# Second attention: inverse roots as exp(-0.5 ln x) on ScalarE, keys and queries rounded by VectorE

### Which function is being tuned?

```python
def forgetting_attention(q, k, v, log_f):          # 8 heads of 64, 16 meta tokens + 1024
    ...
    s = jnp.einsum('bqhd,bkhd->bhqk', qb, kb, preferred_element_type=jnp.float32) * scale
    decay = cum[:, :, lo:hi, None] - cum[:, :, None, :hi]
    s = jnp.where(causal, s + decay, NEG_INF)
    p = jax.nn.softmax(s, axis=-1)
    outs.append(jnp.einsum('bhqk,bkhd->bqhd', p.astype(vb.dtype), vb))
def head_rms_norm(y, n_groups, g):
    ...
    y = yf * lax.rsqrt(jnp.mean(yf * yf, axis=-1, keepdims=True) + EPS_2)
    return (y.reshape(b, l, c) * g).astype(y.dtype)
...
h = h + jnp.einsum('ble,ed->bld', y, w_out[layer])
```

### What was edited?

ScalarE takes Ln where it took Sqrt, and two units later one Exp with scale -0.5, which gives the inverse root; VectorE's four reciprocals go. VectorE makes `KH2` and `QH2` of pairs 1 to 3 itself, just ahead of its subtractions, and takes over the waits that stood before the copy; those of pair 0 stay on ScalarE.

```diff
-                nc.scalar.activation(KH2[:], K2[:, c, :], ACT.Copy).then_inc(kq_hi, 1)
...
-                nc.scalar.activation(QH2[:], Q2[:, c, :], ACT.Copy).then_inc(kq_hi, 1)
...
             def roots(c):
                 act.wait_ge(hn_kept, 4 * (c + 1))
-                nc.scalar.activation(K2[:, c, 0:S], K2[:, c, 0:S], ACT.Sqrt).then_inc(hn_root, 1)
+                nc.scalar.activation(K2[:, c, 0:S], K2[:, c, 0:S], ACT.Ln).then_inc(hn_root, 1)
+
+            def inverse_roots(c):
+                act.wait_ge(hn_root, 4 + c + 1)
+                nc.scalar.activation(K2[:, c, 0:S], K2[:, c, 0:S], ACT.Exp, scale=-0.5).then_inc(hn_inv, 1)
...
-                if s == 3 and c + 1 < PAIRS:
-                    keys_hi(c + 1)
-                if s == 4 and c + 1 < PAIRS:
-                    queries_hi(c + 1)
                 if s == 6 and c >= 1:
                     roots(c - 1)
+                if s == 8 and c >= 1:
+                    inverse_roots(c - 1)
...
             roots(PAIRS - 1)
+            inverse_roots(PAIRS - 1)
             heads_hi(PAIRS - 1)
...
             def keys_lo(c):
+                if c >= 1:
+                    dve.wait_ge(ext_in[(c - 1) % 2], 96 * ((c - 1) // 2 + 1))
+                    for e in range(2):
+                        dve.wait_ge(slot_in[e], 80 * c)
+                    v.tensor_copy(KH2[:], K2[:, c, :]).then_inc(kq_hi, 1)
                 dve.wait_ge(kq_hi, 2 * c + 1)
...
             def queries_lo(c):
+                if c >= 1:
+                    v.tensor_copy(QH2[:], Q2[:, c, :]).then_inc(kq_hi, 1)
                 dve.wait_ge(kq_hi, 2 * c + 2)
...
-            def inverse(c, q):
-
-                dve.wait_ge(hn_root, 4 + c + 1)
-                s = slice(q * 2 * P, (q + 1) * 2 * P)
-                v.reciprocal(K2[:, c, s], K2[:, c, s]).then_inc(hn_inv, 1)
-
             def scaled(c):
-                dve.wait_ge(hn_inv, 4 * (c + 1))
+                dve.wait_ge(hn_inv, c + 1)
...
-                if 7 <= s < 11 and c >= 1:
-                    inverse(c - 1, s - 7)
...
-            for q in range(4):
-                inverse(PAIRS - 1, q)
             scaled(PAIRS - 1)
```

More of the change, by code:

```diff
@@ L2314, in _, with keys_hi, queries_hi @@
                 value_taken(n)
[L2316 to L2322, removed]
-                nc.scalar.activation(KH2[:], K2[:, c, :], ACT.Copy).then_inc(kq_hi, 1)
-            def queries_hi(c):
-                if c == 0:
-                    act.wait_ge(evacuated, USE[C_IN2 + I_Q] + 1)
-                nc.scalar.activation(QH2[:], Q2[:, c, :], ACT.Copy).then_inc(kq_hi, 1)
+            def keys_hi():
+                wait_freed(act, (IN2, 20, 1))
+                nc.scalar.activation(KH2[:], K2[:, 0, :], ACT.Copy).then_inc(kq_hi, 1)
+            def queries_hi():
+                act.wait_ge(evacuated, USE[C_IN2 + I_Q] + 1)
+                nc.scalar.activation(QH2[:], Q2[:, 0, :], ACT.Copy).then_inc(kq_hi, 1)
             def max_hi(h):
@@ L2367, in conv_hi @@
                 nc.scalar.activation(CVH[:, c, :], CU[:, c, META:], ACT.Copy).then_inc(cv_hi, 1)
-            keys_hi(0)
-            queries_hi(0)
+            keys_hi()
+            queries_hi()
             act.wait_ge(rows_left, 1)
```

### What does the profiler show before the change?

The page is one execution under the profiler, slowest core; times in us unless marked ns, Lnnn a source line. Parts: engine busy times, 40 slices in busy tenths (PEclk is TensorE's granted clock), DMA queues, the critical chain, the costliest instruction groups (busy, mean ns, idle before and its releaser), DMA issues.

```text
span 2016.8 us, 24991 instructions
## 1 busy us (share of the span) xinstructions
PE 1944.6 (96%) x9204; PEld 1561.3 (77%) x9204; DVE 1297.8 (64%) x1858; ACT 729.4 (36%) x1221; POOL 1135.8 (56%) x936
## 2 busy tenths in 40 slices
PE   8999999999999999989999989999999999999997
PEld 7787877788777788778887555687788887888885
DVE  5127653679998997351674676467544447777778
ACT  4002553342236452330211554324322324545542
POOL 3222114559988996535443100127777778988884
PEclk9999999999999999999999999999999999999999
DMA  5332116545555554548425442345656668675652
GB/s 194 134 120 81 43 43 237 186 168 195 170 177 167 167 185 150 173 141 253 164 86 133 106 89 53 144 151 164 219 198 225 230 199 306 221 269 205 214 194 99
DMA packets 104504, 335.43 MB, mean 166 GB/s; under 512 B 12672, under 2 KB 12928, under 8 KB 103616
## 3 DMA queue, kind: packets, MB, share of 16 engines
q1 hardware_dynamic: 55616, 192.74, 29.3%
q0 software_dynamic: 30384, 106.44, 15.6%
q10 hardware_dynamic: 18384, 34.66, 4.7%
HBM read 272.75 MB, written 46.20 MB: 158 GB/s over the span
## 4 chain that ended last, share of the span: by engine, by line
POOL 40%; issue 34%; PE 15%; DMA 6%; DVE 3%; ACT 1%; POOLq 0%; ACTq 0%; SPq 0%; DVEq 0%
PE PS L1262 13%; POOL WL L979 13%; DMA WH<-weights 5%; POOL VSL L1198 4%; POOL RBM L1042 3%; POOL WL L1193 2%; POOL SQH L1042 2%; POOL WSL L1097 2%; POOL WH L965 2%; POOL XR L1097 2%; POOL WL L1060 1%; POOL VS L1182 1%; POOL VS L1190 1%; POOL WL L1069 1%; POOL VS L1185 1%
## 5 line engine op out<-in xcount | busy, mean ns | idle before, releaser
L1262 PE MATMUL PS<-XHM,WH 128*128 128x512 f32 (+2 forms) x1440 | 519.0, 382 | 18.4 <-POOL WL L979 7.9
L1262 PE MATMUL PS<-XLM,WH 128*128 128x512 f32 (+2 forms) x1440 | 506.8, 374 | 0.0
L1262 PE MATMUL PS<-XHM,WL 128*128 128x512 f32 (+2 forms) x1440 | 506.7, 374 | 0.0
L965 POOL DMA_DIRECT2D WH<-weights x149 | 84.7, 568 | 692.9 <-PE PS L1262 671.4
L979 POOL TENSOR_TENSOR WL<-WRAW,WH 128x1024 fp32r<-128x1024 f32 x148 | 359.6, 2430 | 30.1 <-DMA WH<-weights 27.2
L1262 PEld LDWEIGHTS PS<-XHM,WH 128*128 128x128 f32 x1440 | 267.1, 190 | 79.9 <-issue 15.5
L1262 PEld LDWEIGHTS PS<-XLM,WH 128*128 128x128 f32 x1440 | 272.8, 189 | 48.7 <-issue 1.4
L1262 PEld LDWEIGHTS PS<-XHM,WL 128*128 128x128 f32 x1440 | 272.5, 189 | 48.2
L2794 DVE SCALAR_TENSOR_TENSOR PS<-G,TAPW,PS 128x512 f32<-128x512 f32 x319 | 215.8, 755 | 0.6
L3358 DVE TENSOR_TENSOR ACC<-ACC,PS 128x1024 f32<-128x1024 f32 (+1 forms) x113 | 119.6, 1073 | 15.3 <-PE PS L1262 12.5
L1262 PE MATMUL PS<-OPH,VSH 128*128 128x512 f32 x256 | 99.9, 390 | 2.3 <-issue 2.0
(11 more groups left out here) (390 smaller groups left out, 3998.6 us busy)
## 6 DMA issues: line engine op xcount, KB each, us to landing
WRAW<-weights SPq DMA_DIRECT2D x211, 512.0 KB, 3.5
WH<-weights POOLq DMA_DIRECT2D x195, 512.0 KB, 4.6
OPR<-inner SPq DMA_DIRECT2D x56, 512.0 KB, 6.4
inner<-STAGE ACTq DMA_DIRECT2D x56, 256.0 KB, 4.4
inner<-TOUT ACTq DMA_DIRECT2D x48, 256.0 KB, 4.6
XTOK<-x SPq DMA_DIRECT2D x8, 512.0 KB, 9.8
x_kept<-X SPq DMA_DIRECT2D x4, 1024.0 KB, 7.5
X<-x_kept SPq DMA_DIRECT2D x8, 512.0 KB, 5.0
```

The source lines that it names most:

```text
L965: g.dma_start(WH[:, u, :], weights[WORDER[p]]).then_inc(w_hi[u], 16)
L1262: m = nc.tensor.matmul(dst[:, a:b], w, v[:, a:b], start=first and n == 0, stop=last and n == 2)
```

### How fast was the old version?

| what | value |
|---|---|
| time, median of 3 runs | 2014.63 us (2013.74 to 2017.73) |
| profiled execution, own time | 2018.71 us, span 2016.8 us |
| busy in the span: TensorE, VectorE, ScalarE | 96%, 64%, 36% |
| stretch of the attention, 1108 to 1275 us | TensorE busy 150.12 of 167 us |
| 1275 to 1297 us, after the last unit | TensorE busy 21.28 of 22 us |
| table loads of ScalarE in the attention | 4 before the root, 4 before the exponential, 1283 ns each |
| Abs, Exp, Ln in a row (line 2305) | 3 activations, 2 table loads |

### What was expected?

It took TensorE as the longest engine, waiting in pairs 1 and 2 for the chain behind the rounded queries. About 11 us lost, less 4 given back, made 7 us slower: 2021 us, range 2013 to 2027.

### Faster or slower?

New time over old: 1.0056, so slower.

| what | before | after |
|---|---|---|
| time, median of 5 runs | 2015.33 us (2013.74 to 2017.73) | 2026.22 us (2023.19 to 2029.81) |
| ratio, with its 95% interval | | 1.0056 (1.0042 to 1.0070) |
| profiled execution, span | 2016.8 us | 2021.1 us |
| first exponential of the attention, start | 1105.91 us | 1098.91 us |
| first to last exponential of the attention | 165.49 us | 178.91 us |

The kernel became 10.9 us slower. The two spans differ by 4.3 us only, because the profiled execution of after came to the attention 7.0 us earlier, with the same code ahead of it. Ahead of the attention TensorE's clock was at the lower of its two levels (1.2 instead of 2.4 GHz) for 27.3 us in the trace of before and for 17.1 us in that of after; at half the speed that is an estimated 5.1 of the 7.0 us. So the attention is compared from its own start: it took 13.42 us longer.

A forecast was written before the change was run, and what follows sets the result against it.

The forecast's parts named there:

- The chain: Pairs 1 and 2: TensorE waits for rounded queries, transfers, row maxima, then second head's scores, 7.8 us after copy; little slack.
- strongest case for a faster kernel: Transfers have more slack or finish faster, freed VectorE shortens waits: near 2009 us; chance 0.12 of faster by over 0.2%.
- The delay: Queries' copy, moved to VectorE behind the keys' operations, gives the second signal at about 1161.5, some 4.6 us later.
- The loss by the delay: Late queries' copy costs 4 to 4.5 us in each of pairs 1 and 2, 2 in pair 0, about 11 us.
- the give-back: Pairs 1 and 2: last two reciprocals no longer precede the maxima's reductions, about 2 us saved per pair, 4 in all.
- ScalarE's stall: ScalarE still loads two tables per pair, so its stall of TensorE stays.
- The tail: After the heads, removed reciprocals are off the path: last remainder done at 1290.56, TensorE has other blocks until about 1297.

### Why was the prediction right in its direction and its cause, and low in its size?

**Main cause.** The change lets the rounded queries of the next pair come 4.63 us later in each pair (16.45 us into pair 1 instead of 11.82, and the same in pair 2), because on VectorE they stand behind a reduction (1.23 us), the rounding and the subtraction of the keys (0.70 and 1.24 us) and a norm copy (0.68 us). The transfers of keys and queries start when they are rounded, the row maxima go out behind them in the same queue, and TensorE's next scores need those maxima. TensorE stood still for 3.50 and 4.36 us there, and for 4.54 us in the first pair, 12.4 us in all; the attention got 13.42 us longer, the kernel 10.9 us (2026.22 against 2015.33). Of the wait in the first pair not all need come from the change: with only the roots changed, which touches nothing there, the same tile waited 1.78 us, and before not at all. The cause is shown by the move of one thing: with the same two roundings on the same engine, with the same roots, but in unit 3 instead of units 4 and 5, the kernel took 2014.4 us, against 2016.07 us for the kernel before in that series, and its attention 165.51 us, against 165.49. Not the engine and not the work, but the place in VectorE's order costs the time.

**The chain, right.** The prediction named this chain and saw little slack in it: scores 7.8 us after the queries' copy. After the change they came 7.76 us after it again, so nearly all of the delay passed through. The prediction's strongest case for a faster kernel, that the transfers have more slack or finish faster when they start later, did not come: the last row of maxima went out 5.82 us behind the copy before and 5.84 us after.

**The delay, right.** Estimated at 4.6 us from a subtraction of 1.24 us, a norm copy of 0.69 us and two roundings of 0.6 to 1.1 us; measured 4.63 us, with roundings of 0.67 and 0.70 us. With the 1.24 us by which the subtraction started behind the queries' copy and a small subtraction of 0.3 us, the terms as listed add up to 4.7 to 5.7 us, so the 4.6 us took the low end of the roundings, and the roundings came out near it.

**The loss by the delay, too small.** It was put at 4 to 4.5 us in pairs 1 and 2 and 2 us in pair 0, 11 in all, which less the give-back made the forecast of 2021 us; the measured 2026.22 us stands just inside the end of its range, 2027. With the rounding moved alone and the old roots kept, the attention was 17.96 us longer, 4.46, 5.04 and 6.81 us of it in pairs 0, 1 and 2, and the kernel took 2038.7 us. Two terms were low. Pair 0 was given more slack than it had: its tile waited 4.54 us, not 2, of which up to 1.78 us may not be the change's. And TensorE's clock after a wait had no term at all. In pair 2 the granted clock was 1.00 before and 0.90 after; behind the wait of 4.36 us TensorE was at the lower level, 1.2 instead of 2.4 GHz, and a product of 400 columns took 1.14 us that had taken 0.65. These are the rows of that product and of the exponentials around it, before and after:

```profile
1211.02 0.60 ACT L2342 ACTIVATE PT<-PS 128x512 f32<-128x512 f32 x1 [0.97 <-PE PS L1661]
...
1211.59 0.65 PE L1656 MATMUL PS<-QQ,KK 128*128 128x400 f32 x1
...
1214.46 0.50 ACT L2342 ACTIVATE PT<-PS 128x400 f32<-128x400 f32 x1
```

```profile
1217.69 0.60 ACT L2336 ACTIVATE PT<-PS 128x512 f32<-128x512 f32 x1 [5.12 <-PE PS L1661]
...
1218.94 1.14 PE L1656 MATMUL PS<-QQ,KK 128*128 128x400 f32 x1
...
1223.49 0.50 ACT L2336 ACTIVATE PT<-PS 128x400 f32<-128x400 f32 x1
```

The next unit's exponential came 5.80 us behind the one before it, where it had come 3.44 us behind: 2.36 us more, after the wait itself was over. In pair 1 the kernel before had a shorter such spell at the same place already (granted clock over the pair 0.96, after 0.90), and the same step took 4.98 us against 4.35, 0.63 us more.

**What the freed VectorE gives back, too large when counted alone.** The prediction gave back 4 us, 2 in each of two pairs, because the last two reciprocals stand in front of the reductions of the maxima. In the full change the step from unit 12 to unit 13 was indeed 1.50, 1.51 and 1.28 us shorter in pairs 1 to 3, 4.3 us in all. But the roots changed alone made the kernel 2015.27 us, against 2016.07 (ratio 0.9980 to 1.0005): a gain that can't be told from none. The steps are there too, 1.3 to 1.5 us sooner at unit 13 of three pairs, where before TensorE waited 0.56 to 0.81 us for VectorE; but ScalarE's new Exp stands among the exponentials that TensorE reads and puts unit 9 0.95 us later, and spells at the lower clock took most of the rest. Beside the late rounding the give-back counts for more, since TensorE then waits for the transfers anyway: in pair 1 the exponential of unit 9 is done at 1163.03 us, and the scores that wait for the transfers start at 1166.91. The attention of the full change was 4.54 us shorter than that with the rounding moved alone. Some 3 us of this are in the last pair, where the second of the two had a clock of 0.96 and the first 1.00, so it isn't all the roots' doing. Between those two the medians differ by 12.5 us; the traces put only 4.5 of them in the attention, and the executions also came to the attention 8.1 us apart. Ahead of it the clock was at the lower level for 34.1 us with the rounding moved alone and for 17.1 us in the full change, at half the speed an estimated 8.5 us. The three executions with the new roots all came at 1098.9 to 1099.4 us, the two with the old ones at 1105.9 and 1107.0; whether that is chance no run shows, but a lasting gain of 7 us it isn't, as the roots alone gave 4.0 us at most by the interval.

**ScalarE's stall, right.** TensorE's wait of 2.06 us for the exponential in unit 7 was there before and after: Ln needs a table load of 1283 ns, as Sqrt did, and the next exponential another. These are the changed kernel's groups, 1085 to 1310 us:

```profile
L2336 ACT ACT_TABLE_LOAD x4 | 5.1, 1283 | 11.2 <-PE PS L1661 11.2
L2353 ACT ACT_TABLE_LOAD x4 | 5.1, 1283 | 0.1
L2357 ACT ACT_TABLE_LOAD x1 | 1.3, 1283 | 0.0
```

Nine loads, where before had eight: the last Exp, behind the last Ln, has its own. A tenth stands at 1379.9 us, ahead of the Sqrt of the norm that follows, where before had none; it was done 1.2 us before that Sqrt began, at 1382.4, and VectorE waited 1.8 us for the result in both kernels. The Trainium skill, "ScalarE: Activation LUTs", section "Table sets: the hidden batching unit", names a set that holds both exp and ln, and counts one load for the two. This trace shows otherwise for the loads as they were placed here: each step from Ln to Exp and back took a load.

**The tail, right.** The last remainder of the heads was done 14.28 us after the last exponential instead of 19.16, and the output projection gained nothing by it: with the roots changed alone and with the rounding moved alone, the first residual addition came 26.03 and 26.01 us after the last exponential, before 26.02.

### What carries over to other kernels?

Before an operation is given to a less loaded engine, look what stands ahead of it in that engine's order and who waits for its result: 1.4 us of rounding on an engine with 27 us to spare cost 11 us, because its signal starts a queue of transfers, and nothing of that cost remained when it was put 4.6 us earlier in the same engine's order. A wait of TensorE of several microseconds can have a second price in the granted clock behind it, here up to 2.36 us behind a wait of 4.36, which a sum of waits leaves out. A gain and a loss in one change are worth being run alone: here the gain was next to nothing by itself.

### What did the runs show of the hardware that was not expected?

A VectorE operation on SBUF can be stretched by GpSimd. With the rounding moved alone, the keys' rounding of pair 0 took 2.89 us instead of 0.70: it began 0.1 us after a GpSimd subtraction of 2.43 us, and ended 0.56 us after that one's end. In the kernel before, a subtraction of 512 columns met the same GpSimd instruction and took 2.48 us instead of 0.69. In all five traces the operation on SBUF that met this instruction ended 0.56 us after its end. A copy out of PSUM that ran inside it in the changed kernel kept its 0.68 us. The rows of the timelines, rounding moved alone:

```profile
1114.32 2.43 POOL L979 TENSOR_TENSOR WL<-WRAW,WH 128x1024 fp32r<-128x1024 f32 x1
...
1114.42 2.89 DVE L3053 CAST KH<-K 128x1040 fp32r<-128x1040 f32 x1
```

This is part of why pair 0 waited 6.81 us there and, behind a subtraction stretched to 1.85 us, 4.54 us in the full change; the rest of the difference is TensorE, which came to the tile 2.8 us sooner in the pair there. Pair 0 also differs for another reason: with the roots alone, which change nothing there, it was 2.01 us longer at a granted clock of 0.92 instead of 0.96, and the queries' copy, still on ScalarE, ended 10.36 us into the pair instead of 8.70. So differences of up to 2 us in pair 0 need be no effect of a change.

The same wait of 2.06 us is followed by the lower clock in one run and not in another: in the last pair the two products behind it took 1.12 us before, and 2.08 us with the roots changed alone, at the lower of the two levels (granted clock over the pair 1.00 and 0.95).
